# Three projections, their merge and a norm as token rows, on eight cores

## The chip, the cores and the metric

The kernel runs on the 8 cores of one Trainium2 chip. Each core computes 64 of the 512 output tokens, from all the weights, and no core waits for another. The metric is the device time of the slowest core in microseconds.

## The reference, cut to what is computed

```python
mod = silu(c) @ w_ada + b_ada                     # shift1, scale1, gate1, shift2, scale2, gate2
h = modulate(rmsnorm(x, g_norm1), shift1, scale1)
xr, gr, q, k, v, fl, mg = split(h @ w_in)
hr = rg_lru(causal_dwconv(xr))                    # 10 blocks of 128 channels
y_rnn = gelu(gr) * hr                             # 1280 wide
y_attn = forgetting_attention(q, k, v, log_sigmoid(fl + b))   # 8 heads of 128
g_r, g_a = split(sigmoid(mg))
merged = g_r * (y_rnn @ w_proj_rnn) + g_a * (y_attn @ w_proj_attn)
x = x + gate1 * (merged @ w_out)
h = modulate(rmsnorm(x, g_norm2), shift2, scale2)
gf, uf = split(h @ w_ffn_up)                      # 3072 wide each
x = x + gate2 * ((gelu(causal_dwconv(gf)) * uf) @ w_ffn_down)
return modulate(rmsnorm(x, g_final), shift_f, scale_f)
```
All is float32; the model is 1024 wide.

## The kernel before

A core needs 64 own tokens and, for the FFN's convolution, the two tokens before them (the halo), 66 in all. Most activations are kept with channels on the 128 partitions and tokens along the free dimension.

**The weight stream.** All weights but the second part of `w_ada` come in chunks of 1 MB (16 tiles of 128x128), in the order of `STREAM`: `ada1`, `xr`, `q`, `gr`, `kt`, `mg` (merge gates), `pr` (recurrent projection, 5 chunks), `v`, `pa` (attention projection, 4), `out` (4), then `uf` and `gf` in turn (12 each), then `down` (12). SP issues them one by one (line 464) into a ring of 9 slots. Ahead of each it waits until TensorE has read the chunk that was in the slot; what is behind it in SP's queue waits too. From `out` 3 on there are 7 more slots in memory that has come free. GpSimd issues the 24 chunks of the second part of `w_ada` on its own queue into two buffers, and VectorE sums them (lines 879 and 882).

**The order of work.** `panel_order` writes out by hand in which order TensorE fills its 8 PSUM banks; a bank is filled again once ScalarE or VectorE has drained the panel that was eight places ahead. The stages: `xr` and the gates of the recurrence tile by tile, `q`, `gr`, `qw` (q times the keys' weights), `mg`, scores `s`, transposes `p_t` of the probabilities, `pv` (probabilities times x, from `x_nat`), `o`, `pa`, `out`, the second norm, the FFN, `down`, the last norm.

**The projections `pr`, `pa` and `out`** (`project`, line 1252) keep a 128x128 weight tile stationary and move 96 columns, of which 66 are tokens. Their results have channels on partitions; VectorE multiplies them by the gates (`prg`, `pag`), adds them (`merged`), and adds the residual (`x1`, line 1157), with gate1 as a value per partition. The second norm sums squares over partitions with a matmul (line 1267); the rescaled `xn2` gets its shift on ScalarE (line 778) and becomes `h2`, which the FFN reads. `x1_rows` turns `x1` into rows for the last residual (line 1332).

**Rows.** Other products are made the other way round: the tokens are stationary and the weights move, 512 columns at a time. The 64 own tokens fill half of the array's columns, so that two matmuls (channels 0 to 511 and 512 to 1023) share it; the halo's fill a quarter, and four share it. `mg` and `gf` (`gate_chunk`, lines 1548 and 1554), `uf` and `down` (`product_rows`, line 1589) are such. The rows of `mg` are copied, turned by transposes (line 1598), the halo's with a matmul that also adds the quarters (line 1569), and then put through the sigmoid. `bcast` (lines 1320 and 1323) makes rows of a modulation vector, the same for every token.

`x_nat` and `x_own` are loaded once the scores are done, behind `pa` 1 in SP's queue.

Of the kernel before, what the change touches and what calls it, by code (L numbers as in the profile page):

```python
# [28 lines left out]
ALU = mybir.AluOpType  # L29
# [36 lines left out]
LATE = 7  # L66
ADA_RING = 2
# [6 lines left out]
ADA_AT_TILE = {4: 4, 6: 5, 8: 6}  # L74
# [23 lines left out]
V_END = V_BFG + 1  # L98
# [7 lines left out]
def panel_order():  # L106
# [7 lines left out]
    for t in range(NR):  # L114
        if t + 2 < NR:
            o += [("xr", t + 2, "A")]
        if t == 0:
            o += [("fl_rows", 0, "D")]
        if t in Q_AT_TILE:
            o += [("q", Q_AT_TILE[t], "A")]  # L120
        o += [("gate_r", t, "A"), ("gate_i", t, "A")]
        if t == 0:
            o += [("fl", 0, "D")]
        if t == 2:
            o += [("decay_q", 0, "D")]
        if t in ADA_AT_TILE:
# [11 lines left out]
    o += [("o", 1, "A"), ("pa", 0, "D"), ("pa", 1, "D"), ("bcast", 1, "D"),  # L138
          ("out", 0, "D"), ("out", 1, "D"), ("bcast", 3, "A"), ("ss2", 0, "D"), ("bcast", 2, "D"), ("x1_rows", 0, "A")]
# [27 lines left out]
LATE_FROM = CHUNK_NO["out", 3]  # L167

FIRST_OF_PAIR = {"v": 0, "pa": 2, "out": 4}


def slot_of(n):

    if n < LATE_FROM:
        return n % RING, n // RING
    late = n - LATE_FROM
    order = [(LATE_FROM + i) % RING for i in range(RING)]
    order = [RING, RING + 1] + order[:4] + [RING + 2, RING + 3] + order[4:] + [RING + 4, RING + 5, RING + 6]
    slot = order[late % (RING + LATE)]
    before = 0 if slot >= RING else sum(1 for m in range(LATE_FROM) if m % RING == slot)  # L180
    return slot, before + late // (RING + LATE)


def chunk_before(n):

    slot, load = slot_of(n)
    return next((m for m in range(n) if slot_of(m) == (slot, load - 1)), None)


def last_reader(name, c):  # L190

    last = TILES * c + TILES - 1
    return {"xr": ("xr", last // KD) if c else ("shift_xr", 0), "q": ("q", last // KD // HH),
            "ada1": ("ada_rows", c // 2), "gr": ("gr", 0 if last // KD < 7 else 1), "kt": ("qw", last // 4), "mg": ("mg_halo", 0),
            "pr": ("pr", last // NR // 4), "v": ("o", last // KD // HH), "pa": ("pa", last // KD // 4),
            "out": ("out", last // KD // 4), "gf": ("gf_halo", c // KD), "uf": ("uf", c // 4)}[name]


def build_program():
# [6 lines left out]
    x_own_in = dram("x_own", [P, KD, Q])  # L206
# [9 lines left out]
    row_in = dram("rows_in", [8, T])  # L216
# [3 lines left out]
    with ctx:  # L220
# [50 lines left out]
        def own(name, tiles, width=Q):  # L271
            return own_flat(name, tiles, width)[:, 0:tiles * width].rearrange("p (a b) -> p a b", a=tiles)
        streamed = {name: own_flat(name, n) for name, n in (("yatt", H), ("merged", KD))}
        own_kb += 2.25
        pag = own("pag", KD)
        streamed |= {name: own_flat(name, n) for name, n in (("q_t", H), ("yrnn", NR))}
        q_t, yatt, yrnn, merged = (streamed[name][:, 0:n * Q].rearrange("p (a b) -> p a b", a=n)
                                   for name, n in (("q_t", H), ("yatt", H), ("yrnn", NR), ("merged", KD)))
        gl, hr, gates = own("gl", NR), own("hr", NR), own("gates", 2 * KD)
        cum = at("cum", own_kb, [P, T])  # L280
        x_own = own("x_own_sb", KD)
        own_used = own_kb
        cum_q = at("cum_q", own_used, [P, P])
        cum_halo = at("cum_halo", own_used + 0.5, [P, TG])
        assert own_kb <= 102

        own_kb = 0
        x1, xn2 = own("x1", KD), own("xn2", KD)
        h2_flat, sq2_flat = own_flat("h2", KD), own_flat("sq2", KD)
        h2, sq2 = (a[:, 0:KD * Q].rearrange("p (k q) -> p k q", k=KD) for a in (h2_flat, sq2_flat))  # L290
        gate2_rows, shift_rows, gain_rows = (at(n, 10 + 2 * i, [P, T]) for i, n in enumerate(("gate2_rows", "shift_rows", "gain_rows")))
        assert own_kb <= 10
# [4 lines left out]
        y_rows = sq_rows  # L297
        own_kb = 32.25
# [4 lines left out]
        ms2, rs2, newton2 = (own(n, 1) for n in ("ms2", "rs2", "newton2"))  # L303
        assert own_kb <= 46.25
        uf_rows = [at(f"uf_rows{n}", 46.25 + 2 * n, [P, T]) for n in range(2)]
        gf_rows = [at(f"gf_rows{n}", 50.25 + 2 * n, [P, T]) for n in range(3)]

        mg_rows = [at(f"mg_rows{n}", kb, [P, T]) for n, kb in enumerate((90, 92, 74.25))]
# [10 lines left out]
        pick_halo = at("pick_halo", 130.3125, [P, TG])  # L319
        pick = at("pick", 130.5, [P, P])  # L320
# [3 lines left out]
        row_const = at("row_const", 205.75, [8, T])  # L324
# [3 lines left out]
        w_ring += [at(f"w_late{n}", kb, [P, CHUNK]) for n, kb in enumerate((66.25, 58.25, 109, 117, 76.25, 84.25, 92.25))]  # L328

# [15 lines left out]
        sum3, ms3, rs3, newton3 = (cols(1) for _ in range(4))  # L345
# [9 lines left out]
        w_loaded = [sem(f"w_loaded{n}") for n in range(RING + LATE)]  # L355
# [6 lines left out]
        mask_loaded, own_loaded, nat_loaded = sem("mask_loaded"), sem("own_loaded"), sem("nat_loaded")  # L362
# [21 lines left out]
        chunk_done = {name: sem(f"{name}_chunk_done") for name in ("mg", "gf")}  # L384
# [51 lines left out]
        def _(sp):  # L436
# [3 lines left out]
            for n, (name, c) in enumerate(STREAM):  # L440
# [27 lines left out]
                if (name, c) == ("pa", 1):  # L468
# [1278 lines left out]
```

## Time and profile before

| | |
|---|---|
| device time, 2 runs | 437.08 and 438.36 us, median 437.72 |
| the profiled execution's own time | 438.14 us |
| its span, slowest of 8 cores (core 1) | 436.5 us (the others 433.0 to 435.7) |
| TensorE, matmuls | 407.7 us busy, 93% |
| TensorE, weight loads | 249.7 us, 57% |
| VectorE | 215.6 us, 49% |
| ScalarE | 138.8 us, 32% |
| DMA | 123.44 MB, mean 283 GB/s over the span |

The span runs from the first to the last instruction of one core; the device time has 1.6 us around it. Matmuls are pipelined and their ends are modelled, so a stretch with TensorE at 100% may hold some slack. One float32 matmul shows as two records ("x8" is four matmuls). The granted clock is the share of 2.4 GHz that TensorE got.

### The profile page before, as it was taken

What the parts mean: (1) busy time and instruction counts of PE and PEld (TensorE: products, weight loads), DVE (VectorE), ACT (ScalarE), POOL (GpSimd) and SP (SyncE); (2) the same over time, 40 slices, a digit from 0 to 9 for tenths busy, and PEclk for the clock granted to TensorE, in tenths of its full rate; (3) what the DMA queues carried; (4) which work ended last, traced back from release to release, by engine and by line L of the source; (5) the groups of instructions that cost most, each with busy time, mean ns of one, the idle gap of its engine ahead of it and who ended that gap; (6) DMA issues with size and microseconds to landing.
All of it is one profiled execution on the core that took longest, in us unless ns stands there. A gap on an engine that the chain in (4) does not pass through costs nothing.

```text
span 436.5 us, 6707 instructions; the slowest of 8 cores (433.0 to 436.5 us)
## 1 busy us (share of the span) xinstructions
PE 407.7 (93%) x2276; PEld 249.7 (57%) x2276; DVE 215.6 (49%) x456; ACT 138.8 (32%) x231; POOL 23.7 (5%) x80
## 2 busy tenths in 40 slices
PE   1679999999999999999999989999999999999993
PEld 0234634444459999822787878888989422242330
DVE  0062766999899997643476642253010400028143
ACT  4141456957676892301330101010100300032220
POOL 6200000000000010000000100000000000000000
PEclk9969999999999999999999999999999699999998
DMA  7999999753636999999999999286999999999910
GB/s 220 315 332 346 341 344 335 252 189 119 210 143 229 289 306 308 342 340 348 343 341 342 326 298 331 80 267 223 321 309 336 332 333 339 354 342 348 337 80 24
DMA packets 18368, 123.44 MB, mean 283 GB/s; under 512 B 2056, under 2 KB 2568, under 8 KB 3872
## 3 DMA queue, kind: packets, MB, share of 16 engines
q1 hardware_dynamic: 14880, 97.86, 67.5%
q0 software_dynamic: 3456, 25.17, 16.8%
q8 instruction: 19, 0.31, 0.3%
q14 instruction: 13, 0.11, 0.1%
HBM read 122.75 MB, written 0.26 MB: 282 GB/s over the span
## 4 chain that ended last, share of the span: by engine, by line
PE 87%; DMA 7%; DVE 2%; issue 1%; SPq 1%; ACT 1%; DVEq 0%; ACTq 0%
PE ps L1252 19%; PE ps L1346 17%; PE ps L1589 10%; PE ps L1548 8%; PE ps L1475 7%; PE ps L1554 5%; DMA x_t_sb<-x_t 4%; PE ps L1356 4%; PE ps L1418 3%; DMA x_nat_sb<-x_nat 3%; PE ps L1453 2%; PE ps L1454 2%; PE ps L1455 2%; PE ps L1308 1%; DVE h_t L924 1%; PE ps L1598 1%
## 5 line engine op out<-in xcount | busy, mean ns | idle before, releaser
L882 DVE SCALAR_TENSOR_TENSOR acc<-ada_w,c_pad,acc 128x512 f32<-128x512 f32 x84 | 63.1, 751 | 12.3 <-DMA ada_w<-w_ada 4.6
L1346 PE MATMUL ps<-h_t,w_ring 128*128 128x512 f32 x128 | 58.1, 608 | 0.0
L1346 PEld LDWEIGHTS ps<-h_t,w_ring 128*128 128x128 f32 x128 | 24.6, 195 | 29.8 <-issue 29.8
L1252 PEld LDWEIGHTS ps<-h_t,w_ring 128*128 128x128 f32 x288 | 32.6, 192 | 1.0 <-issue 1.0
L1252 PE MATMUL ps<-h_t,w_ring 128*128 128x96 f32 x288 | 32.8, 275 | 0.0
L1185 DVE TENSOR_SCALAR cv<-gf,vec_sb 128x64 f32<-128x64 f32 x24 | 5.9, 307 | 51.7 <-ACT gf L796 51.7
L1475 PE MATMUL ps<-p_t,x_nat_sb 128*128 128x264 f32 x128 | 28.9, 387 | 2.1 <-DMA x_nat_sb<-x_nat 2.1
L1475 PEld LDWEIGHTS ps<-p_t,x_nat_sb 128*128 128x128 f32 x128 | 24.2, 190 | 6.2 <-issue 2.2
L532 POOL DMA_DIRECT2D ada_w<-w_ada x24 | 13.0, 540 | 253.8 <-DVE acc L882 226.3
L953 DVE SCALAR_TENSOR_TENSOR xc<-xr,vec_sb,xc 128x511 f32<-128x511 f32 (+2 forms) x30 | 22.5, 750 | 3.1
L1294 PE MATMUL ps<-w_ring,c_pad 128*32 128x512 f32 x64 | 10.9, 812 | 10.7 <-DMA w_ring<-w_ada 10.7
L1346 PE MATMUL ps<-x_t_sb,w_ring 128*128 128x512 f32 x32 | 16.8, 686 | 2.6 <-DVE x_t_sb L900 2.6
L1356 PE MATMUL ps<-xc,lru_w 128*128 128x512 f32 x40 | 19.0, 596 | 0.0
L1252 PEld LDWEIGHTS ps<-yrnn,w_ring 128*128 128x128 f32 x160 | 18.1, 192 | 0.9 <-issue 0.8
L1252 PE MATMUL ps<-yrnn,w_ring 128*128 128x96 f32 x160 | 18.2, 275 | 0.0
L1252 PE MATMUL ps<-pv,w_ring 128*128 128x96 f32 x128 | 14.7, 276 | 1.8 <-DVE pv L1098 1.8
L1252 PEld LDWEIGHTS ps<-pv,w_ring 128*128 128x128 f32 x128 | 14.4, 192 | 2.6 <-issue 2.6
L1548 PE MATMUL ps<-w_ring,h_t 128*64 128x512 f32 x64 | 15.5, 605 | 0.0
L1098 DVE TENSOR_SCALAR pv<-ps,small,mod 128x264 f32<-128x264 f32 x8 | 4.4, 552 | 22.1 <-PE ps L1475 22.1
L1308 PEld LDWEIGHTS ps<-ones,acc 128*128 128x128 f32 x80 | 10.7, 205 | 8.0 <-issue 8.0
L1252 PE MATMUL ps<-yatt,w_ring 128*128 128x96 f32 x128 | 14.5, 275 | 0.7 <-ACT yatt L757 0.7
L1548 PE MATMUL ps<-w_ring,h 128*64 128x512 f32 x64 | 15.1, 594 | 0.0
(253 smaller groups left out, 604.5 us busy)
## 6 DMA issues: line engine op xcount, KB each, us to landing
ada_w<-w_ada POOLq DMA_DIRECT2D x24, 1024.0 KB, 10.3
w_ring<-w_ada SPq DMA_DIRECT2D x8, 1024.0 KB, 16.2
w_ring<-w_mg SPq DMA_DIRECT2D x8, 1024.0 KB, 12.9
w_ring<-w_gf SPq DMA_DIRECT2D x8, 1024.0 KB, 10.9
w_ring<-w_down SPq DMA_DIRECT2D x7, 1024.0 KB, 18.7
w_late<-w_uf SPq DMA_DIRECT2D x6, 1024.0 KB, 11.7
w_ring<-w_uf SPq DMA_DIRECT2D x6, 1024.0 KB, 11.1
w_ring<-w_xr SPq DMA_DIRECT2D x5, 1024.0 KB, 33.6
```

Source lines behind the costliest of these rows:

```text
L532: pool.dma_start(ada_w[i % ADA_RING][:, :, :].rearrange("p k n -> p (k n)"), ada2_in[i])\
L882: ve.scalar_tensor_tensor(a, w[:, j], c_pad[:, k, 0:1], a, ALU.mult, ALU.add).then_inc(ada_part, 1)
L953: ins = ve.scalar_tensor_tensor(y_[:, d:T], x_[:, 0:T - d], tap(d), y_[:, d:T], ALU.mult, ALU.add)
L1252: ins = te.matmul(ps[:, bank, col:col + W], weight(name, tile0 + k), rhs(k), start=k == 0, stop=k == k_tiles - 1)
L1308: ins = te.matmul(ps[:, bank, j:j + W], a[:, P * j:P * j + P], ones[:, 0:W], start=True, stop=True)
L1346: ins = te.matmul(ps[:, bank, :], weight("xr", KD * t + k), rhs(k), start=k == 0, stop=k == KD - 1)
L1356: te.matmul(ps[:, bank, :], lru_w[:, 2 * t + which], xc[t % 3][:, :], start=True, stop=True)\
L1418: ins = te.matmul(ps[:, bank, Q * j:Q * j + W], weight("kt", KD * h + 4 * half + j), tiles_of(streamed["q_t"])(h), start=True, stop=True)
L1475: ins = te.matmul(ps[:, bank, 0:HQ], x_nat[:, kb, P * k:P * k + P], p_t[:, kb, HQ * half:HQ * half + HQ], start=kb == 0, stop=kb == NB - 1)
L1548: ins = te.matmul(ps[HALF * (r % 2):HALF * (r % 2) + OWN, own_banks[r // 2], :], gate_tokens[name](k, HALO, Q), w[:, cols:cols + T], start ...
L1554: ins = te.matmul(ps[TG * g:TG * g + TG, halo_bank, :], gate_tokens[name](k, 0, TG), w[:, T * g:T * g + T], start=c % KD == 0, stop=last)
L1589: ins = te.matmul(ps[HALF * s:HALF * s + OWN, bank, :], tokens(k), w[:, T * (2 * kk + s):T * (2 * kk + s) + T], start=k == 0, stop=k == k_ ...
```

## The change

- `pr`, `pa` and `out` are made as rows, chunk by chunk, with own and halo tokens apart (`row_chunk`); their weights are packed as for `uf`.
- `pr`'s chunks 0 to 2 stand before scores 2, 3 and 4 after scores 3; `pa`'s chunks 0 and 1 before `o` 1, 2 and 3 after it.
- The merge gates stay rows: the sigmoid reads the PSUM banks of `mg`, and `mg`, `mg_edge` and their transposes go. Merge, gate1, residual and sum of squares are done on rows. gate1 is made as rows by a fifth broadcast, in place of `ada` 4 and 5.
- Merged rows are turned for `out`: own tokens by transposes (`turn`), halo by `fold_edges`. `x1` comes out as rows, so `x1_rows` is no panel any more. `h2` is made by matmuls of these rows against a diagonal matrix of the norm's factors; ScalarE and VectorE drain half each and apply gain and shift.
- The four `q` chunks and `out` 0 get space of their own, used once (`OPENED`); `pa` 3 gets the first late slot. Each other chunk takes the slot that is read out first. `gr`, `pr`, `pa` and `out` now tell SP of every chunk read.
- Broadcast 0 stands after `p_t`, 3 and 2 around `out`; `mg` 0 stands before `s_parts`. `x_nat` is issued behind `pa` 2, and `x_rows` takes the place of `x_own`.

```diff
+SLOTS = RING + LATE + 5
-ADA_AT_TILE = {4: 4, 6: 5, 8: 6}
+ADA_AT_TILE = {8: 6}
+GATE1_AT_TILE = 5
...
-    o += [("mg_own", 0, "A"), ("mg_own", 1, "A"), ("mg_halo", 0, "A"), ("s_parts", 0, "A"), ("ada", 9, "D"),
-          ("mg", 0, "A"), ("mg", 1, "A"), ("mg_edge", 0, "A"), ("s", 0, "D"), ("s", 1, "D"), ("s", NT, "D"),
-          ("pr", 0, "D"), ("bcast", 0, "D"), ("s", 2, "D"), ("s", 3, "D"), ("pr", 1, "D")]
+    o += [("s_parts", 0, "A"), ("mg_own", 0, "A"), ("mg_own", 1, "A"), ("mg_halo", 0, "A"), ("ada", 9, "D"),
+          ("s", 0, "D"), ("s", 1, "D"), ("s", NT, "D"), ("s", 2, "D"), ("s", 3, "D"), ("pr_halo", 0, "D"), ("pr", 0, "D")]
     o += [("p_t", t, "D") for t in range(NT + 1)]
+    o += [("bcast", 0, "D")]
...
-    o += [("o", 1, "A"), ("pa", 0, "D"), ("pa", 1, "D"), ("bcast", 1, "D"),
-          ("out", 0, "D"), ("out", 1, "D"), ("bcast", 3, "A"), ("ss2", 0, "D"), ("bcast", 2, "D"), ("x1_rows", 0, "A")]
+    o += [("o", 1, "A"), ("pa_halo", 0, "D"), ("pa", 0, "D"), ("turn_edge", 0, "A"), ("bcast", 1, "A"), ("turn", 0, "A"),
+          ("turn", 1, "D"), ("bcast", 3, "A"), ("out_halo", 0, "D"), ("out", 0, "D"), ("out_edge", 0, "D"), ("bcast", 2, "A"),
+          ("ss2", 0, "D"), ("h2", 0, "A"), ("h2", 1, "D")]
...
+OPENED = {("q", 0): RING + LATE, ("q", 1): RING + LATE + 1, ("q", 2): RING + LATE + 2, ("q", 3): RING + LATE + 3,
+          ("pa", 3): RING, ("out", 0): RING + LATE + 4, ("gf", 0): RING + 1, ("gf", 1): RING + 2, ("uf", 2): RING + 3,
+          ("uf", 7): RING + 4, ("gf", 7): RING + 5, ("uf", 8): RING + 6}
...
+                    if slot in (RING + LATE, RING + LATE + 1):
+                        wait_panel(sp, "xr", 1)
+                        sp.wait_ge(hx_done, KD)
+                    elif slot in (RING, RING + LATE + 4):
+                        wait_panel(sp, "s", 3)
...
-            for i in range(2):
-                b = wait_panel(ve, "pa", i)
-                ve.tensor_tensor(pag[:, 4 * i:4 * i + 4], three(ps[:, b, 0:4 * Q], 4),
-                                 gates[:, KD + 4 * i:KD + 4 * i + 4], ALU.mult).then_inc(dve_drained, 1)
...
+            b = wait_panel(ve, "pa", 0)
+            ve.tensor_tensor(pag[:, :], ps[:, b, :], g_attn[:, :], ALU.mult).then_inc(dve_drained, 1)
+            wait_drained(ve, "pa", 0)
+            ve.tensor_tensor(prg[:, :], pag[:, :], prg[:, :], ALU.add).then_inc(rows_merged, 1)
...
+            b = wait_panel(ve, "out", 0)
+            ve.tensor_tensor(x1_rows[:, :], ps[:, b, :], gt1_rows[:, :], ALU.mult).then_inc(dve_drained, 1)
+            wait_drained(ve, "out", 0)
+            ve.wait_ge(x_rows_loaded, 16)
+            ve.tensor_tensor(x1_rows[:, :], x1_rows[:, :], x_rows[:, :], ALU.add).then_inc(x1_done, 1)
...
+            ve.tensor_reduce(ms2[:, 1:1 + HALO], ps[:, b, 1:1 + KD * HALO].rearrange("p (k q) -> p q k", q=HALO), AX_X, ALU.add)
+            ve.tensor_copy(ms2[:, 0:1], ps[:, b, 0:1]).then_inc(dve_drained, 1)
+            wait_drained(ve, "ss2", 0)
+            ve.tensor_scalar(ms2, ms2, 1.0 / D, EPS, ALU.mult, ALU.add).then_inc(ms2_done, 1)
+            rsqrt(ms2, rs2, newton2, root2)
+            ve.tensor_scalar(rs2_diag[:, :], ident[:, :], rs2[:, 0:1], None, ALU.mult).then_inc(diag2_done, 1)
...
+            def row_chunk(name, c, ks, tokens):
...
+                def own_rows():
+                    for kk, k in enumerate(ks):
+                        for s in range(2):
+                            ins = te.matmul(ps[HALF * s:HALF * s + OWN, own_bank, :], tokens[:, k, HALO:Q],
+                                            w[:, T * (2 * kk + s):T * (2 * kk + s) + T], start=c == 0 and kk == 0, stop=last and kk == 1)
+                    return ins
+
+                def halo_rows():
+                    for s in range(2):
+                        for kk, k in enumerate(ks):
+                            g = 2 * s + kk
+                            ins = te.matmul(ps[TG * g:TG * g + TG, halo_bank, :], tokens[:, k, 0:TG],
+                                            w[:, T * (2 * kk + s):T * (2 * kk + s) + T], start=c == 0, stop=last)
...
+            def run_h2(i):
+
+                bank = free_bank("h2", i)
+                te.wait_ge(diag2_done, 1)
+                for j in (2 * i, 2 * i + 1):
+                    ins = te.matmul(ps[:, bank, P * j:P * j + P], x1_rows[:, P * j:P * j + P], rs2_diag[:, :], start=True, stop=True)
+                ins.then_inc(panel_done, 1)
...
+            for name, i, _ in PANELS:
+                if (name, i) == ("s", 2):
+                    pr_chunks((0, 1, 2))
+                if (name, i) == ("o", 1):
+                    pa_chunks((0, 1))
```

## Rows read from the trace of the kernel before

**Rows 1.** Top of the page: the span and TensorE's busy time.
```profile
span 436.5 us, 6707 instructions; the slowest of 8 cores (433.0 to 436.5 us)
...
PE 407.7 (93%) x2276; PEld 249.7 (57%) x2276; DVE 215.6 (49%) x456; ACT 138.8 (32%) x231; POOL 23.7 (5%) x80
```

**Rows 2.** Stretches: length, busy us (instructions) per engine, granted clock, DMA share, GB/s.
```profile
100.00:120.00 20.00, 20.00 (x54) 9.41 (x53) 18.22 (x32) 14.26 (x20) 1.05 (x2) 1.00 0.48 168
260.00:280.00 20.00, 17.87 (x94) 15.50 (x95) 7.93 (x14) 2.29 (x4) 0.84 (x4) 1.00 0.69 234
340.00:360.00 20.00, 19.47 (x97) 7.63 (x98) 3.75 (x14) 3.76 (x12) 0.00 (x0) 0.83 1.01 335
360.00:380.00 20.00, 20.00 (x110) 5.18 (x108) 0.00 (x0) 0.60 (x1) 0.00 (x0) 1.00 1.00 347
```

**Rows 3.** Line 464 from 396.6 to 397 us: the last chunk's issue and landing.
```profile
L464 SPq DMA_DIRECT2D w_ring<-w_down x1: 328/328/328, 396.8 to 396.8; - x1
...
DMA to landing us min/median/max: 21.5/21.5/21.5
```

**Rows 4.** Chain that ended last, up to `pa`: start us, us, what.
```profile
121.19 0.86 PE ps L1308 x8
...
183.21 1.87 PE ps L1548 x8
185.07 1.00 PE ps L1554 x8
...
208.89 0.87 PE ps L1598 x8
209.77 0.79 PE ps L1569 x8
...
224.74 9.10 PE ps L1252 x80
233.84 1.00 PE ps L1320 x4
234.85 1.01 PE ps L1323 x4
...
248.18 12.90 DMA x_nat_sb<-x_nat
...
307.25 14.50 PE ps L1252 x128
```

**Rows 5.** Timeline, attention: start us, us, what, [idle before <-releaser].
```profile
251.10 0.48 DVE L1074 TENSOR_SCALAR prob<-prob,small 128x512 f32<-128x512 f32 x1
...
261.22 14.48 PE L1475 MATMUL ps<-p_t,x_nat_sb 128*128 128x264 f32 x64 [2.12 <-DMA x_nat_sb<-x_nat]
...
299.15 1.10 PE L1252 MATMUL ps<-pv,w_ring 128*128 128x96 f32 x8 [0.92 <-DVE pv L1098]
```

**Rows 6.** Chain that ended last, from `out` on.
```profile
323.76 12.68 PE ps L1252 x112
...
337.11 1.80 PE ps L1252 x16
...
346.13 1.71 PE ps L1332 x16
347.84 1.88 PE ps L1589 x8
...
412.98 15.62 PE ps L1589 x72
```

**Rows 7.** Timeline of the last norm.
```profile
428.69 0.69 DVE L1211 TENSOR_TENSOR x_rows<-ps,gate_rows 128x512 f32<-128x512 f32 x1 [8.22 <-PE ps L1589]
...
431.21 0.35 PE L1649 MATMUL ps<-small,pair 128*128 128x1 f32 x2 [2.63 <-ACT sq_rows L831]
...
433.38 0.88 DVE L1222 SCALAR_TENSOR_TENSOR sq_rows<-xg_rows,small,shift_rows 128x256 f32<-128x256 f32 x2 [0.18 <-DVE small L853]
```

**Rows 8.** A stretch of core 5, with columns as in rows 2.
```profile
210.00:212.00 2.00, 2.00 (x4) 1.15 (x4) 0.00 (x0) 0.00 (x0) 0.00 (x0) 0.50 1.00 369
```

More of the change, by code:

```diff
@@ L166, with slot_table @@
 CHUNK_NO = {key: n for n, key in enumerate(STREAM)}
-LATE_FROM = CHUNK_NO["out", 3]
-FIRST_OF_PAIR = {"v": 0, "pa": 2, "out": 4}
-def slot_of(n):
[L174 to L181, printed above, removed]
+ROW_CHUNKS = {"pr": 5, "pa": 4, "out": 4}
+OPENED = {("q", 0): RING + LATE, ("q", 1): RING + LATE + 1, ("q", 2): RING + LATE + 2, ("q", 3): RING + LATE + 3,
+          ("pa", 3): RING, ("out", 0): RING + LATE + 4, ("gf", 0): RING + 1, ("gf", 1): RING + 2, ("uf", 2): RING + 3,
+          ("uf", 7): RING + 4, ("gf", 7): RING + 5, ("uf", 8): RING + 6}
+def slot_table():
+    table, turn, loads = [], [], [0] * SLOTS
+    for n, key in enumerate(STREAM):
+        before = None
+        if n < RING:
+            slot = n
+        elif key in OPENED:
+            slot = OPENED[key]
+        else:
+            before = turn.pop(0)
+            slot = table[before][0]
+        table.append((slot, loads[slot], before))
+        loads[slot] += 1
+        if slot < RING + LATE:
+            turn.append(n)
+    return table
+SLOT_TABLE = slot_table()
+def slot_of(n):
+    return SLOT_TABLE[n][:2]
 def chunk_before(n):
-    slot, load = slot_of(n)
-    return next((m for m in range(n) if slot_of(m) == (slot, load - 1)), None)
+    return SLOT_TABLE[n][2]
 def last_reader(name, c):
     last = TILES * c + TILES - 1
[L193 to L196, printed above, removed]
+    return {"xr": ("xr", last // KD) if c else ("shift_xr", 0), "ada1": ("ada_rows", c // 2), "kt": ("qw", last // 4),
+            "v": ("o", last // KD // HH), "uf": ("uf", c // 4)}[name]
 def build_program():
@@ L575, in _ @@
             wait_panel(pool, "s", 3)
-            clear(streamed["yatt"], H * Q)
-            clear(streamed["merged"], KD * Q)
             for half in range(2):
@@ L1160, in _ @@
[L1160 to L1167 removed]
+            b = wait_panel(ve, "pa_halo", 0)
@@ L1261, in h_own @@
                 return h_flat[:, T * k + Q0:T * k + Q0 + W]
-            def sum_of_squares(name, squares, width, ready, ks=range(KD)):
-                bank = free_bank(name, 0)
-                for k in ks:
-                    ready(k)
-                    ins = te.matmul(ps[:, bank, 0:width], ones[:, :], squares(k), start=k == 0, stop=k == KD - 1)
-                if KD - 1 in ks:
-                    ins.then_inc(panel_done, 1)
             def run_ss1():
@@ new lines, in pr_chunks, with pa_chunks, out_chunks @@
+            def pr_chunks(cs):
+                te.wait_ge(yrnn_done, 2)
+                for c in cs:
+                    row_chunk("pr", c, (2 * c, 2 * c + 1), yrnn)
+            def pa_chunks(cs):
+                for c in cs:
+                    wait_drained(te, "o", c // 2)
+                    row_chunk("pa", c, (2 * c, 2 * c + 1), yatt)
+            def out_chunks():
+                wait_drained(te, "turn_edge", 0)
+                for c in range(4):
+                    if c % 2 == 0:
+                        wait_drained(te, "turn", c // 2)
+                    row_chunk("out", c, (c, c + 4), merged)
@@ new lines, in fold_edges, with run_turn_edge @@
+            def fold_edges(name, rows):
+                bank = free_bank(name, 0)
+                te.wait_ge(edge_step, 6)
+                for j in range(FR):
+                    ins = te.matmul(ps[:, bank, 4 * j:4 * j + 4], rows[:, P * j:P * j + P],
+                                    edge_pair[:, :, :].rearrange("p s q -> p (s q)"), start=True, stop=True)
+                ins.then_inc(panel_done, 1)
+            def run_turn_edge(_):
+                te.wait_ge(rows_merged, 1)
+                fold_edges("turn_edge", prgh)
```

366 lines of the change are left out of this document (199 added, 167 removed).

## The prediction

> **What bounds the kernel now.** I read the page's top first [rows 1]: TensorE is busy for 407.7 of 436.5 us, and nothing else comes near it. A busy TensorE is not yet the bound, so the next view is the engines and the DMA by stretch [rows 2]: in the recurrent stage TensorE has no gap while the DMA engines are half idle (0.48), around the attention it loses about two of 20 us and the DMA is at 0.69, and from 340 us on both are full, at 335 to 347 GB/s. In such a place either could set the end. The last weight chunk decides it [rows 3]: issued at 396.8 us, it lands 21.5 us later, at 418.3. The last down projection reads nine chunks in 15.62 us [rows 6], 1.74 each, so the last one is first read at 412.98 + 8 x 1.74 = 426.9. It has waited 8.6 us. So TensorE sets the end, and the weight stream stands 8.6 us behind it as the next bound: TensorE time saved ahead of the FFN counts in full for 8.6 us, and beyond that only if the stream comes earlier too.
>
> **The thirteen chunks.** As before, a chunk of `pr`, `pa` or `out` is 16 small matmuls with the weight tile stationary and 96 moving columns. `pr`'s two and a half chunks take 9.10 us [rows 4], 3.64 each; `pa`'s four 14.50 [rows 4], 3.63; `out`'s four 12.68 + 1.80 [rows 6], 3.62. As rows the tokens are stationary and the weights move, 512 columns at a time: four matmuls for the own tokens and four for the halo. The trace doesn't show this for these products, but the merge gates are made exactly so: 1.87 us for the four own ones, 1.00 for the four halo ones [rows 4], 2.87 a chunk. The lower bound is the down projection's rate for the own part, 1.74 [rows 6], so 2.74; the upper bound is no overlap between the halves and quarters of the array, under the rivals. I take 2.87, since the order of half and quarter is that of the gates.
>
> By the Trainium skill (TensorEngine Tiling (Array Packing), Key Properties) changing the tiling mode drains TensorE, and a row chunk changes it twice. The gates pay this too: four own matmuls take 1.87 between halo blocks [rows 4] against 1.74 in the down projection, which never changes mode [rows 6]. By the rule's price read so, 0.13 us a chunk, it is in the 2.87 already; without it the sum would be 1.7 us lower.
>
> **The sum along TensorE**, stretch by stretch:
> - Recurrent stage: two gate1 sums (0.86 each [rows 4]) go, one broadcast of gate1 as rows comes; its like takes 1.00 + 1.01 [rows 4]. +0.3. ScalarE's new copy of it lies where VectorE is busy 18.22 of 20 us [rows 2] and TensorE waits for nothing; its lead there hides the copy. Uncovered it costs about what VectorE needs for as many values, 0.7 [rows 7].
> - Merge gates: the sigmoid now reads the rows, so eight transposes and the edge fold go: 0.87 + 0.79 [rows 4]. -1.7.
> - Ahead of scores 2 and 3: 9.10 of `pr` and 2.01 of broadcast 0 become three chunks, 8.6. -2.5.
> - End of scores to the first `pv` matmul: now 248.18 to 261.22, 13.0 us, of which 2.12 is a wait for `x_nat` [rows 5], whose transfer takes 12.9 us from the end of the scores [rows 4]. The work there is 9.1 + 1.8. Afterwards it is two chunks (5.7), the transposes of p (1.8) and broadcast 0 (2.0), 9.6. If `x_nat` still takes 12.9 the stall only grows; alone its 2 MB need 6.2 us at 340 GB/s. The queue ahead of it will be shorter (below). I take 10.5, ends 9.6 and 13.0. -2.5. The softmax is no rival to it: VectorE's last normalisation ended 3.4 us after the scores (251.58 [rows 5]), and two chunks still cover 5.7.
> - `pa` chunks 0 and 1 stand between the last `pv` and `o` 1 and cover its wait of 0.92 for VectorE [rows 5]. -0.9. `pa` itself: 14.50 to 11.5. -3.0.
> - New before `out`: edge fold (0.8), four transposes (half of 0.87), and broadcast 3 moved up from behind `out` (1.0). +2.2. They cover VectorE's two multiply-and-add pairs and both copies of the turned rows; uncovered these are about 3 us.
> - `out` with its share of the sum of squares, from 323.76 to 337.11 + 1.80 [rows 6]: 15.15 to 11.5. -3.7.
> - End of `out` (338.91) to the first FFN matmul (347.84 [rows 6]): 8.9 us. New chain: multiply, add, square with its sum, matmul, square root, four small VectorE steps. The last norm of the kernel is that same chain [rows 7]: down ends at 428.60, its norm matmul starts at 431.21, and the scaled rows begin at 433.38, 4.8 us after. Added are broadcast 2, which holds TensorE 0.2 longer, the halo's sum of squares and two more small VectorE steps (0.8), the diagonal (0.3), two matmuls against it and ScalarE's first copy (1.2): 7.3. The four matmuls replace `x1_rows` (1.71 [rows 6]), which is off the path. But TensorE is idle for some 3 us there. It has a granted clock of 0.83 over these 20 us now [rows 2], that is 1.2 instead of 2.4 GHz for 6.8 us, most of it over broadcasts that nobody waited for. Afterwards part of it will lie over FFN chunks; every us of it there costs half a us. I take 2.0 (ends 0 and 3.4). +0.4.
>
> Sum: 0.3 - 1.7 - 2.5 - 2.5 - 0.9 - 3.0 + 2.2 - 3.7 + 0.4 = -11.4 us. The FFN's own work is unchanged.
>
> **Does the weight stream follow?** The sum exceeds 8.6, so it must. The four `q` chunks go to space outside the ring, and so `kt` can load as the recurrent stage frees slots, while the DMA is at 0.48. That takes 4 MB, 4 x 3.1 us at 340 GB/s, out of the saturated stretch behind it, and shortens the queue ahead of `x_nat`. At the end of the scores `pa` 3 and `out` 0 start at once in space of their own. Followed through the new slot table: SP's last stop is `gf` 6, which waits for the read of `uf` 0, at about 336. Everything before it has landed by then, and `gf` 6 to `down` 11 are 23 chunks, 71 us: 407. Then the last chunk is needed at 415.5. Slack 8, nothing lost.
>
> So the profiled execution's 438.14 us (span 436.5 and 1.6 around it) become 426.7, and the median of the runs, 437.72, is 0.4 lower than that execution: **426.3 us**, a ratio of 0.974.
>
> **Rivals.**
> 1. *The stream does not come earlier.* Then the last chunk lands at 418.3 as now [rows 3], its 1.74 us of matmuls end at 420.0 where they end at 428.6 now: 8.6 off, 429.1 us. For it: the DMA is full from 340 us on. Against it: the idle shares of [rows 2] ahead. 0.12.
> 2. *The clock.* Light stretches of TensorE can lower it: on core 5 it is at 0.50 from 210 us [rows 8], behind the transposes and folds of the gates, where core 1 has none. The new 4.2 us between `pa` and `out` are of that kind, and so is broadcast 0 with the transposes of p. Each such stretch costs up to 3.4 us, and the slowest of eight cores counts: 429.7 with one, 433 with two. Against it: the gates' own light stretch is shortened. 0.15.
> 3. *Slower: the row chunks don't reach the gates' rate.* In `pr`, `pa` and `out` each chunk has two token tiles and changes mode again. If neither halves nor quarters overlapped, eight matmuls at 0.93 (half of what a pair takes, 1.87 [rows 4], doubled) are 7.5 us, and 13 x 4.6 = 60 us are added. Without any gain stands the change at a chunk of 2.87 + 11.4/13 = 3.75 us, and it is 2% slower from 4.4. Here the page's rule on the drain would work; by the gates' row it costs 0.13. With all other ways to lose: 0.08.
> 4. *Better:* no `x_nat` stall (-0.9), own matmuls at 1.74 (-1.7), FFN at full clock (-2.0): 421.7. 0.12.
> My forecast, 424 to 429, has the remaining 0.53.
>
> **Numbers.** The forecast is 426.3. Its own range is 424 to 429; with the better case's end and one to two clock stretches it is 421.5 to 432. About 2% (8.8 us) is what a measurement of this kernel can tell from no change; the limit is 429.0. Forecast and better case give 0.65 for faster, and a little of rival 1, whose time is at the limit: 0.66. Same: rivals 1 and 2 nearly whole, 0.26. Slower: 0.08.
>
> **What would show it.** The groups of `yrnn`, `yatt` and `merged` at 2.87 us a chunk; no transposes of gate rows; `pv` starting about 10 us after scores 3, with or without a wait for `x_nat`; no wait before `o` 1; 7 us from `out` to `uf` 0; the granted clock there and between `pa` and `out`; the last chunk's landing near 407 and 8 us of slack. The forecast is wrong if a chunk takes over 3.2 us, if TensorE waits for a weight chunk in the down projection, or if the norm's chain is longer than 10 us.

## The result, and the profile after

| | before | changed kernel |
|---|---|---|
| device time, median | 439.44 us (42 runs) | 437.45 us (43 runs) |
| ratio | | 0.9958, 95% interval 0.9944 to 0.9973 |
| span of the profiled execution, slowest core | 436.5 us (core 1) | 435.4 us (core 7) |
| the other cores | 433.0 to 435.7 us | 427.7 to 433.3 us |

Eleven of the 42 executions, twelve of the 43 and all of a first round of e5 to e8 (not shown) were disturbed, with the cores of one die or both at a lower clock, and took 450 us or more; the medians in the table count them, the ratios and every figure below leave them out.

The change makes the kernel 0.4% faster; 426.3 us was forecast, a ratio of 0.974. The top of the page, beside [rows 1]:

```profile
span 435.4 us, 6235 instructions; the slowest of 8 cores (427.7 to 435.4 us)
...
PE 405.4 (93%) x2044; PEld 210.8 (48%) x2044; DVE 216.7 (50%) x454; ACT 142.2 (33%) x231; POOL 23.6 (5%) x77
```

A tenth of TensorE's matmul records are gone (2276 to 2044), and it is busy for only 2.3 us less. The chain of waits of core 7 shows why; it answers to [rows 4] and [rows 6] (start us, us, what):

```profile
186.68 12.36 DMA ada_w<-w_ada
...
233.98 12.57 DMA ada_w<-w_ada
...
253.13 1.46 PE ps L1512 x8
254.59 1.90 PE ps L1373 x4
256.49 1.91 PE ps L1376 x4
258.39 15.34 PE ps L1523 x64
...
298.28 0.99 PE ps L1560 x8
299.27 1.87 PE ps L1552 x8
...
315.98 1.03 PE ps L1592 x8
317.00 1.00 PE ps L1373 x4
318.01 1.71 PE ps L1376 x4
319.72 1.05 PE ps L1608 x4
320.76 1.90 PE ps L1373 x4
322.67 3.61 PE ps L1552 x8
326.28 1.87 PE ps L1560 x8
...
334.88 1.87 PE ps L1552 x8
...
342.84 2.04 PE ps L1625 x8
344.89 3.61 PE ps L1697 x8
...
412.02 15.63 PE ps L1697 x72
```

Three things are to be seen. A row chunk takes 0.99 + 1.87 = 2.86 us, as forecast. From 182 us to the softmax the chain no longer runs through TensorE: it runs through the loads of `w_ada` and their sums; of these loads the first and the last of four stand here. And the same lines come at two prices: four matmuls of L1552 take 1.87 or 3.61 us, L1373 1.00 or 1.90. The stretches say why (length, busy us and instructions of each engine, granted clock, DMA share, GB/s):

```profile
120.00:140.00 20.00, 20.00 (x107) 13.78 (x106) 18.37 (x32) 14.38 (x21) 1.05 (x2) 1.00 0.47 161
140.00:160.00 20.00, 20.00 (x170) 19.04 (x169) 18.22 (x32) 17.29 (x24) 1.58 (x3) 1.00 0.46 148
...
254.00:260.00 6.00, 6.00 (x17) 2.43 (x17) 4.09 (x9) 0.00 (x0) 0.00 (x0) 0.50 1.02 309
...
320.00:328.00 8.00, 8.00 (x24) 1.63 (x22) 0.49 (x2) 1.46 (x4) 0.00 (x0) 0.50 1.02 317
...
342.00:348.00 6.00, 5.16 (x16) 2.79 (x18) 2.44 (x10) 1.29 (x4) 0.00 (x0) 0.51 0.09 37
```

A granted clock of 0.50 is 1.2 of 2.4 GHz. The kernel before had a stretch of it behind `out` [rows 2]; now two more lie at 254 and 320 us. The last of these rows also shows the DMA engines standing idle (0.09) just ahead of the FFN.

Around the end of the scores, core 7's timeline:

```profile
242.42 0.39 PE L1503 MATMUL ps<-h_lo,qw_hi 128*128 128x512 f32 x1
...
252.03 0.63 PE L1512 MATMUL ps<-ident,prob 128*128 128x128 f32 x4 [2.62 <-DVE prob L1115]
253.13 0.92 PE L1512 MATMUL ps<-ident,prob 128*128 128x128 f32 x4 [0.48 <-DVE prob L1115]
```
```profile
246.72 0.49 DVE L920 TENSOR_SCALAR acc<-ada_w,c_pad 128x512 f32<-128x512 f32 x1 [4.97 <-PE ps L1560]
247.31 2.46 DVE L923 SCALAR_TENSOR_TENSOR acc<-ada_w,c_pad,acc 128x512 f32<-128x512 f32 x3
249.69 0.74 DVE L1106 SCALAR_TENSOR_TENSOR prob<-ps,small,mask_sb 128x512 f32<-128x512 f32 x1
...
252.50 0.49 DVE L1115 TENSOR_SCALAR prob<-prob,small 128x512 f32<-128x512 f32 x1
```

The scores are done at 242.8, and VectorE takes up the softmax of the last of them at 249.7: ahead of it in VectorE's order stands the sum of `w_ada` block 18, which idles 4.97 us (the profile names TensorE's L1560, which isn't what it needs) until that block's last load lands at 246.6, the chain's 233.98 + 12.57.

The last weight chunk, against [rows 3], and the matmuls that read it:

```profile
L501 SPq DMA_DIRECT2D w_late<-w_down x1: 328/328/328, 395.8 to 395.8; - x1
...
DMA to landing us min/median/max: 27.8/27.8/27.8
```
```profile
425.73 1.89 PE L1697 MATMUL ps<-w_late,act 128*64 128x512 f32 x8
```

It lands at 423.6, 2.1 us ahead of its use.

**The ledger**, core 7 of after against core 1 of before, the slowest of each. Every stretch runs from one end on TensorE to the next:

| stretch | forecast | measured | difference |
|---|---|---|---|
| to the end of the scores (248.1, now 242.8) | -3.9 | -5.3 | -1.4 |
| to the first `pv` matmul (13.1, now 15.6) | -2.5 | +2.5 | +5.0 |
| to the end of `pa` (60.5, now 57.5) | -3.9 | -3.1 | +0.8 |
| to `out` (2.0, now 6.8) | +2.2 | +4.8 | +2.6 |
| `out` (15.15, now 14.1) | -3.7 | -1.1 | +2.6 |
| to `uf` 0 (8.9, now 8.1) | -1.6 | -0.8 | +0.8 |
| FFN and `down` (80.8, now 82.8) | +2.0 | +2.0 | 0 |
| sum | -11.4 | -1.0 | +10.4 |

The forecast's +0.4 between `out` and `uf` 0 is split here into its two parts, -1.6 for the chain and +2.0 for the clock. The 1.4 us in the first row come ahead of anything that the change touches on TensorE: by the first `xr` steps, at 52 us, it is 1.6 us earlier. The first load of x lands 0.7 us sooner (at 23.1 for 23.8 us), and the first 24 matmul records behind it take 12.33 us for 13.19. Cores 0 and 6, at 427.7 and 428.3 us, came out well below the rest: `out` kept its clock on the one, and `pv` started 11.0 us after the scores on the other.

### The profile page after: what moved, and what is told of

Same layout as the page of the kernel before. It is cut to its first block, busy times and chain, and to the rows that moved or that the text cites. A ratio compares the mean times of both kernels' runs of the same rounds, so it can differ in the third digit from the quotient of the medians.

```text
span 435.4 us, 6235 instructions; the slowest of 8 cores (427.7 to 435.4 us)
## 1 busy us (share of the span) xinstructions
PE 405.4 (93%) x2044; PEld 210.8 (48%) x2044; DVE 216.7 (50%) x454; ACT 142.2 (33%) x231; POOL 23.6 (5%) x77
## 4 chain that ended last, share of the span: by engine, by line
PE 74%; DMA 15%; DVE 6%; issue 2%; ACT 1%; SPq 1%; DVEq 0%; ACTq 0%; POOLq 0%
PE ps L1390 17%; DMA ada_w<-w_ada 11%; PE ps L1312 11%; PE ps L1697 10%; PE ps L1523 7%; PE ps L1658 5%; DMA x_t_sb<-x_t 4%; PE ps L1400 4%; PE ps L1552 4%; PE ps L1464 3%; PE ps L1666 3%; DVE acc L923 2%; PE ps L1560 2%; PE ps L1373 2%; PE ps L1376 1%
## 5 line engine op out<-in xcount | busy, mean ns | idle before, releaser
L1390 PEld LDWEIGHTS ps<-h_t,w_ring 128*128 128x128 f32 x128 | 24.7, 194 | 31.1 <-issue 31.1
L1523 PE MATMUL ps<-p_t,x_nat_sb 128*128 128x264 f32 x128 | 29.8, 395 | 0.0
L1346 PE MATMUL ps<-w_ring,c_pad 128*32 128x512 f32 x64 | 11.1, 827 | 10.4 <-DMA w_ring<-w_ada 10.4
L1312 PEld LDWEIGHTS ps<-h_t,w_ring 128*128 128x128 f32 x160 | 18.1, 192 | 0.5 <-issue 0.5
L1312 PE MATMUL ps<-h_t,w_ring 128*128 128x96 f32 x160 | 18.2, 275 | 0.0
L920 DVE TENSOR_SCALAR acc<-ada_w,c_pad 128x512 f32<-128x512 f32 x12 | 5.8, 481 | 23.2 <-DMA ada_w<-w_ada 18.2
L1697 PE MATMUL ps<-w_ring,h 128*64 128x512 f32 x64 | 17.2, 664 | 0.0
L1312 PEld LDWEIGHTS ps<-pv,w_ring 128*128 128x128 f32 x128 | 14.4, 192 | 2.3 <-issue 2.3
L1312 PEld LDWEIGHTS ps<-h_t,w_once 128*128 128x128 f32 x128 | 14.5, 192 | 0.5 <-issue 0.5
L1312 PE MATMUL ps<-h_t,w_once 128*128 128x96 f32 x128 | 14.6, 275 | 0.0
L1464 PE MATMUL ps<-q_t,w_ring 128*128 128x96 f32 x128 | 14.5, 275 | 0.0
## 6 DMA issues: line engine op xcount, KB each, us to landing
w_ring<-w_ada SPq DMA_DIRECT2D x8, 1024.0 KB, 15.6
w_late<-w_gf SPq DMA_DIRECT2D x6, 1024.0 KB, 14.4
```

What stands on the lines that cost most here:

```text
L1312: ins = te.matmul(ps[:, bank, col:col + W], weight(name, tile0 + k), rhs(k), start=k == 0, stop=k == k_tiles - 1)
L1390: ins = te.matmul(ps[:, bank, :], weight("xr", KD * t + k), rhs(k), start=k == 0, stop=k == KD - 1)
L1464: ins = te.matmul(ps[:, bank, Q * j:Q * j + W], weight("kt", KD * h + 4 * half + j), tiles_of(q_flat)(h), start=True, stop=True)
L1523: ins = te.matmul(ps[:, bank, 0:HQ], x_nat[:, kb, P * k:P * k + P], p_t[:, kb, HQ * half:HQ * half + HQ], start=kb == 0, stop=kb == NB - 1)
L1697: ins = te.matmul(ps[HALF * s:HALF * s + OWN, bank, :], tokens(k), w[:, T * (2 * kk + s):T * (2 * kk + s) + T], start=k == 0, stop=k == k_ ...
```

## The experiments

Each starts from the changed kernel unless it says otherwise. Theories: **A**, the softmax stands behind a sum that waits for its load; **B**, `x_nat`'s transfer holds `pv`; **C**, light stretches of TensorE lower its clock and the work behind pays; **D**, taking `q` out of the ring brings nothing. "Typical core" is the median span over all cores and runs: 435.4 us for the kernel before, 432.1 for the changed one (32 runs). The times of the kernel before beside the experiments were 440.3 to 440.7 us.

### e1: the sum behind the softmax

```
-            ada_sum(18)
             scores_max(3)
 ...
             bcast_rows(0, gate2_rows)
+            ada_sum(18)
             ada_sum(19)
```

> The changed kernel, with VectorE's sum 18 of the second part of w_ada behind the softmax of scores 3 instead of ahead of it. Theory A (softmax behind a sum that waits for its load): in the changed kernel scores 3 end at 242.88 us, VectorE takes them up at 249.69, TensorE waits 2.62 + 0.48 us before the transposes of p and its clock falls behind that. With the sum moved VectorE takes scores 3 up within 1 us of their end, these waits go, and the first pv matmul comes 13.1 us after scores 3 (x_nat's transfer) instead of 15.5: 2 to 3 us faster than the changed kernel, ratio to the kernel before 0.989 to 0.992. Rival B (x_nat is what counts, as on cores 0, 4 and 6, which waited 1.2 to 3.8 us for it and not for the softmax): the wait moves from the softmax to x_nat, the clock still falls, ratio 0.994 to 0.997, as the changed kernel.

Ratio 0.9898 (0.9857 to 0.994), typical core 430.1 us. The waits for `prob` are gone on all eight cores. On core 1 TensorE now waits once, for the other cause:

```profile
251.24 1.08 PE L1376 MATMUL ps<-acc,ones 128*64 128x512 f32 x4
256.96 5.62 PE L1523 MATMUL ps<-p_t,x_nat_sb 128*128 128x264 f32 x12 [4.64 <-DMA x_nat_sb<-x_nat]
```

From the end of the scores to `pv` the median of the cores is 13.1 us, where it was 14.0. So A is shown, but it was only one of two releases: with it gone TensorE waits 0.6 to 4.8 us for `x_nat`, which takes 10.3 to 14.4 us from its issue. On cores 0, 4 and 6 of the changed kernel `x_nat` was the only wait already, 1.2 to 3.8 us.

### e2: and `x_nat` one place earlier in SP's queue

```
-                if (name, c) == ("pa", 2):
+                if (name, c) == ("pa", 1):
                     wait_panel(sp, "s", 3)
```

> The run before this one and x_nat issued ahead of pa 2 in SP's queue, as in the kernel before the change, instead of behind it. Theory A+B (two waits in one place): with one MB less ahead of it x_nat lands about 3 us sooner, 10 us behind scores 3 instead of 13.1, and pv starts 10 to 11 us behind them; 3 us faster than with the sum moved alone, ratio 0.982 to 0.987. Rival (the transfers of w_ada on the other queue take the share that comes free): x_nat still takes 12 to 13 us and the ratio is that of the run before this one within 0.002.

Two executions, 430.8 and 432.0 us, so no ratio with an interval; typical core 427.3. From the end of the scores to `pv` the median is 10.4 us, on core 0 it is 9.9, with nothing waited for and the clock full:

```profile
249.61 1.08 PE L1376 MATMUL ps<-acc,ones 128*64 128x512 f32 x4
250.73 1.57 PE L1523 MATMUL ps<-p_t,x_nat_sb 128*128 128x264 f32 x6
```
```profile
246.00:252.00 6.00, 5.96 (x36) 3.58 (x35) 4.30 (x9) 0.00 (x0) 0.00 (x0) 1.00 0.99 363
```

One chunk less ahead of `x_nat` in the queue takes 2.7 us off its transfer (median 10.2 for 12.9). So B is shown too. The kernel before issues it at this place; it was the change itself that put it behind one chunk more. By the Trainium skill (DMA: Bandwidth & Descriptors, Issuing engines are not separate DMA queues) transfers run on the same 16 DMA engines and interleave, whichever engine issued them. The traces fit this: while SP's chunks and GpSimd's `w_ada` loads keep the share at 1.0, the 2 MB of `x_nat` take 8 us at the least and 20 at the most over all these runs.

### e4: `q` back in the ring, the rows kept

```
-OPENED = {("q", 0): RING + LATE, ("q", 1): RING + LATE + 1, ("q", 2): RING + LATE + 2, ("q", 3): RING + LATE + 3,
-          ("pa", 3): RING, ...
+OPENED = {("pa", 3): RING, ...
```

> The changed kernel with the four q chunks back in the ring. Theory D (they bring nothing): from mg 5 on each chunk waits for the same read in both tables, mg 5 for kt 0, so the 4 MB that come earlier at 84 to 105 us only leave the DMA idle at 140 to 160 (share 0.46 there against 1.00 in the kernel before). The time is that of the changed kernel within 0.3%: ratio 0.993 to 0.999. Rival (the step of the prediction: 4 MB are taken out of the full stretch and the stream is 12 us ahead): without them x_nat and the last weight chunk come later, TensorE waits in the down projection, ratio 1.005 or more.

Ratio 1.0009 (0.9987 to 1.0031), typical core 436.8, between the two ranges. D falls: `x_nat` takes 14.4 to 19.9 us and lands at 259.5 to 262.8, where it landed at 252.8 to 257.8; from the scores to `pv` the median is 17.7 us. Core 7:

```profile
261.56 1.66 PE L1522 MATMUL ps<-p_t,x_nat_sb 128*128 128x264 f32 x3 [7.91 <-DMA x_nat_sb<-x_nat]
...
325.25 1.94 PE L1551 MATMUL ps<-w_once,merged 128*64 128x512 f32 x8
```

The rival's other half doesn't come: the FFN with `down` takes 82.2 to 82.7 us, as in the changed kernel (82.2 to 82.8), so no wait for a chunk was added there. The kernel before has its `x_nat` at 254.0 to 261.1. What TensorE saves ahead of that place only makes it wait longer there, unless the transfer comes sooner too. Without the `q` move the rest of the change brings nothing; but this rest holds `x_nat` one place later in the queue, which e2 prices at 2.7 us, so it isn't shown that the rows alone bring nothing. The last line above, and those like it on four other cores, are taken up under e3.

### e3: dense matmuls between `pa` and `out`

```
             def run_bcast(i):
+                if i == 1:
+                    fill("bcast", 1, 1)
+                if i == 3:
+                    fill("bcast", 3, 1)
 ...
+            def fill(name, i, n):
+                bank = free_bank(name, i)
+                for _ in range(n):
+                    te.matmul(ps[:, bank, :], x_nat[:, 0, T:T + P], x_nat[:, 0, 0:T], start=True, stop=True)
```

Its result is overwritten.

> The changed kernel with two more dense matmuls (128x512, results never read) in the light stretch between pa and out, one ahead of broadcast 1 and one ahead of broadcast 3. They cost 1.7 us of TensorE. Theory C (the light stretch lowers the clock): in the changed kernel the granted clock is 0.50 from 318.5 to 328.7 us and out's four chunks take 14.1 us instead of 11.5. With the fill the clock stays at 1.00, out takes 11.5, the stretch ahead of it 5.9 instead of 6.8: 3 us faster than the changed kernel, ratio 0.987 to 0.990. Rival (the clock falls for another reason, or the end is set by the weight stream, whose last chunk was only 2.3 us ahead of its use): out still takes 14 us or the time is only 1.7 us longer, ratio 0.996 to 1.001.

Ratio 0.9926 (0.9897 to 0.9954), between the two ranges. `out` takes 11.4 us on all eight cores; in the changed kernel it takes that on core 0 alone, 13.2 to 13.6 on six and 14.1 on core 7. Core 1:

```profile
315.72 1.10 PE L1594 MATMUL ps<-x_nat_sb 128*128 128x512 f32 x2
316.76 1.07 PE L1377 MATMUL ps<-row_const,ident 10*64 10x512 f32 x4
317.76 1.94 PE L1380 MATMUL ps<-acc,ones 128*64 128x512 f32 x4
...
320.54 1.38 PE L1594 MATMUL ps<-x_nat_sb 128*128 128x512 f32 x2
...
322.86 1.94 PE L1556 MATMUL ps<-w_once,merged 128*64 128x512 f32 x8
```

On this core the clock fell all the same (1.94 at 317.76 is the half rate) but was back before `out`. The stretch costs 4.7 us at full clock (core 0 of the changed kernel) and 6.5 with the two fills: they cost 1.8 us, 0.9 each. From the end of `pa` to the end of `out` it is 17.9 us on six cores and 19.5 on the two where the clock fell early, against 19.2 or 19.3 on cores 1 to 6 without. The net gain on the typical core is not shown: it is at 433.1, with 2.2 to 4.7 us of waits ahead of `pv`, and the ratio's interval just meets that of the changed kernel.

One core against eight makes more of the fills than there is. Without them, and with the work between `pa` and `out` unchanged, `out` takes 11.4 us on six cores in e1, five in e2, five in e4, four in e5 and six in e11; with the changed kernel's one that is 27 of 48. With fills (e3, e8, e9, e12) it is all 32. So C is shown for this place, in that dense work keeps the clock for `out`; but the same light stretch loses it only on some cores. Kept without a fill, stretch and `out` take 16.1 us, lost 19.2, with two whole fills 17.9 or, where the clock fell early, 19.5: against the average of the 48 (17.5) the fills bring nothing.

### e6: broadcasts 1 and 3 ahead of `o` 1

```
-    o += [("o", 1, "A"), ("pa_halo", 0, "D"), ... ("bcast", 1, "A"), ("turn", 0, "A"), ("turn", 1, "D"), ("bcast", 3, "A"), ...
+    o += [("bcast", 1, "A"), ("bcast", 3, "A"), ("o", 1, "A"), ("pa_halo", 0, "D"), ... ("turn", 0, "A"), ("turn", 1, "D"), ...
```

> The kernel of e6_bcast_early once more. Theory C: the stretch between pa and out shrinks to 3.5 to 4.5 us, out takes 11.4 us on six or more of the eight cores in place of one, a ratio of 0.989 to 0.994. Rival: out stays at 13.2 us, 0.995 to 0.998.

Ratio 0.9935 (0.9907 to 0.9963), typical core 433.4. The stretch shrinks to 3.2 us, but `out` is at 11.4 on only three cores, 12.7 to 13.1 on the others: neither theory's figure. Core 2 shows what the broadcasts had covered:

```profile
320.89 0.64 PE L1608 MATMUL ps<-ident,prg 128*128 128x128 f32 x4 [0.61 <-DVE prg L1191]
322.30 3.63 PE L1552 MATMUL ps<-w_once,merged 128*64 128x512 f32 x8 [0.77 <-ACT merged L810]
```

Light work went and 1.4 us of new waits came. (The wait of 0.74 us for `o` 1's copy, ahead of `pa` 2, stands in the changed kernel as well.)

### e5: the slots one chunk on

```
-          ("uf", 7): RING + 4, ("gf", 7): RING + 5, ("uf", 8): RING + 6}
+          ("gf", 6): RING + 4, ("uf", 7): RING + 5, ("gf", 7): RING + 6}
```

> The kernel of e5_slots once more, since the chip of that call disturbed nearly every run. Theory W (the stream's stop at gf 6 doesn't set the end): DMA engines full over 340 to 350 us, the last chunk lands at 411 to 419 us, a ratio of 0.993 to 0.998, as without the edit (0.996). Rival: the stream sets the end in part, 0.985 to 0.990.

Ratio 0.9929 (0.9906 to 0.9952), typical core 433.4. On core 7 the idle DMA stretch is filled:

```profile
342.00:348.00 6.00, 5.54 (x18) 2.88 (x20) 2.25 (x8) 1.29 (x4) 0.00 (x0) 0.50 1.01 336
```

The last chunk lands at 414.4 there, 9 us earlier, and over all cores at 405.9 to 418.8. The FFN and `down` take as long as before (82.8), so the stream was not the bound. The ratio is a little under that of the changed kernel (0.9944 to 0.9973), with intervals that meet, and the typical core is 1.3 us above its: no difference is shown.

### e7, e8, e11: the moves together

e11 is e2 + e5. e7 adds e6's order, e8 e3's fills instead.

> The sum behind the softmax, x_nat issued at pa 1 and the slots, without any fill and with the broadcasts where the changed kernel has them. It tells what of the gain of e8_all_fill_b is due to the waits. Theory A and B (most of it is): 431.5 to 434, a ratio of 0.981 to 0.986, out at 13.2 us on some cores. Theory C (the fill does most): 0.987 or more.

> The kernel of e7_all_bcast once more: the sum behind the softmax, x_nat at pa 1, the slots, the early broadcasts. If the losses are separate they add: pv starts at 250 to 255 us, out takes 11.4 us on most cores, 428 to 431 us, a ratio of 0.973 to 0.980. If the stream is the next bound: TensorE waits for chunks in the down projection, 0.981 or more.

> The kernel of e8_all_fill once more: as e7_all_bcast_b with one dense matmul ahead of broadcasts 1 and 3 in place of moving them. Theory C: out at 11.4 us on most cores, 429 to 432 us, 0.975 to 0.983, 0.5 to 1.5 us above e7_all_bcast_b; if moving the broadcasts only moves the clock loss elsewhere, below it.

e11: 0.9813 (0.9773 to 0.9852), typical core 426.7, `out` at 11.4 us on six cores. e7: 0.9849 (0.9783 to 0.9915) from two executions, 427.5, five cores. e8: 0.9822 (0.9779 to 0.9864), 427.5, eight cores. The counts of cores are those with `out` at 11.4 us. e7's ratio lies above its range, e8's and e11's in theirs. The three can't be told apart, so the fills pay for themselves at most; most of the gain is the waits'.

### e9, e10, e12: the clock of the norm

e9 is e8 with two dense matmuls in the norm, while TensorE waits for the diagonal; e10 is e8 with the fills ahead of `out` at half width; e12 has both.

```
+                if i == 0:
+                    te.matmul(ps[:, bank, :], ident[:, :], x1_rows[:, :], start=True, stop=True)
+                    te.matmul(ps[:, bank, :], ident[:, :], x1_rows[:, :], start=True, stop=True)
                 te.wait_ge(diag2_done, 1)
```

> As e8_all_fill_b, and in the norm ahead of the FFN TensorE makes two dense matmuls of x1_rows (128x512) while it would wait 2.56 us for the diagonal; their result is overwritten by the turned rows. Theory C for this place: that wait is what lowers the clock (0.50 from 330 us on, over the four matmuls against the diagonal and the first FFN chunk); with TensorE at work there the h2 matmuls take about 1.0 us in place of 2.05, the first FFN chunk 1.87 in place of 3.16, and the time falls by 1.5 to 2.5 us against e8_all_fill_b (432.1), a ratio of 0.976 to 0.979. Rival: the transposes and folds around it are light too and the clock falls anyway, so the time stays at 0.982 or gets worse by the fill's 0.2.

> As e8_all_fill_b, with the two dense matmuls between pa and out at half their width (256 columns). In e8_all_fill_b each takes 0.9 us, so that the stretch is 6.5 us where it would be 4.7 at full clock. If half of it still keeps the clock, the stretch is 5.6 us, out 11.4 on all cores and the time 0.9 us lower than that of e8_all_fill_b, a ratio near 0.980; if not, out is at 13.2 on some cores again and the ratio at 0.983 to 0.986.

> Half fills between pa and out, as in e10_half_fill, and the fill in the norm, as in e9_norm_fill. If the two act apart, the time is lower than with either, 428.5 to 430.5, a ratio of 0.973 to 0.978: with the waits and the clock losses gone the changed kernel comes within 2 to 4 us of the 426.3 forecast. If the norm's fill brings nothing, it is e10_half_fill's.

On core 0 of e9 the wait shrinks from 2.6 to 0.7 us, and the clock stays up:

```profile
336.28 1.13 PE L1637 MATMUL ps<-rs_diag,x_rows 128*128 128x128 f32 x8 [0.74 <-DVE rs_diag L1218]
337.61 2.03 PE L1709 MATMUL ps<-w_ring,h 128*64 128x512 f32 x8 [0.20 <-ACT h L822]
```
```profile
334.00:338.00 4.00, 3.06 (x14) 1.67 (x14) 1.93 (x11) 1.73 (x6) 0.00 (x0) 1.00 1.02 344
```

From `out` to `uf` 0 it is 7.4 us instead of 8.1 on six cores (all but 2 and 5), and the FFN with `down` takes 80.9 on all eight, where e8 has 81.8 to 82.5. The typical core comes to 425.9, 1.6 us under e8; the device time doesn't show it, with 0.9807 (0.9743 to 0.9871). e10 has two executions, 0.9811 (0.9748 to 0.9873), and can't tell half fills from whole ones. e12 is at 0.9818 (0.9757 to 0.9879), with a typical core of 425.9 and, in the profiled execution, single cores at 421.5 to 427.5. The ratios of e9 and e12 lie above the ranges expected of them: what the typical core gained, the slowest did not.

## Why the prediction was wrong

**Right.** The chunk at 2.87 us: 2.86. The gates' turns: -1.7, and -2.5 for `pr` ahead of the scores, both to 0.1 us once the earlier start is taken off. No wait ahead of `o` 1. The own matmuls stayed at 1.87, not the 1.74 of rival 4. The FFN's clock loss of 2.0 us: 82.8 for 80.8, and e9 shows it as the clock's by taking it away. Rival 3 fell; no run tells what part of 2.87 is a drain between tiling modes. The norm's chain was undersized by 0.8 us: it is 8.1 on all cores, and 0.7 of that is the clock again (e9).

**Wrong, first: "The softmax is no rival to it."** The step took the end of the normalisation, 3.4 us after the scores, as a distance that moves with the scores. In the kernel before VectorE summed block 18 from 245.25 to 248.30, under the last scores, and was free when these ended. That sum hangs on a load of GpSimd's queue, which did not come earlier (its last part landed at 246.6, where it was 245.2). The scores came 5.3 us earlier, and the sum stayed. The last normalisation ends at 253.0, 10.2 us after the scores. e1 takes this away. On cores 0, 4 and 6 the second step was the one that counted.

**Second: 10.5 us from the scores to `pv`.** The forecast weighed 12.9 us for `x_nat` against 6.2 for 2 MB alone and went for a shorter queue. The transfer took 10.8 to 14.3 us. The step left out that the change issues `x_nat` behind `pa` 2 and no more behind `pa` 1, which makes the queue ahead of it longer by one chunk; e2 measures that at 2.7 us. The `q` move does shorten it, by 4 us or so at this place (e4), but only against a kernel whose scores end as early. The lower end, 9.6, is the work alone, and e2's core 0 comes near it, at 9.9. With the clock at half over broadcast 0 (1.90 + 1.91 for 2.0) the step is 5.0 us off, half of the whole miss; 0.8 more, ahead of `pa`'s end, is the same low clock over the first `pv` matmuls.

**Third: the stretch between `pa` and `out`, and `out` itself.** The 4.2 us are 4.7 at full clock, but 6.0 on most cores and 6.8 on core 7, and `out` then pays 1.8 to 2.7 us more than its 11.4. Together 5.2 us on core 7, of which 4.8 are the clock's (2.1 + 2.7). This is rival 2, which the forecast named with its place and its price of up to 3.4 us each and gave 0.15; its case with two such stretches was 433 us. In this execution it came ahead of `out` on seven of eight cores, and at both places on four (1, 2, 5 and 7); on core 7 it cost more than its price. The sum itself had priced a light stretch of 4 to 7 us at full clock twice, while it put 2.0 us on the one behind `out`. That was the inconsistency: the row which bore out the one [rows 2] bore on all three.

**Fourth: "Does the weight stream follow?"** The last chunk was put at 407 us with a slack of 8; it lands at 423.6 with 2.1. The idle time wasn't filled but moved: `kt` loads earlier, and then the DMA share is 0.46 from 140 to 160 us, where it was 1.00 in the kernel before. And `gf` 6 does wait for `uf` 0's read, as followed, but that read ends at 348.5, not at 336, while the DMA engines have nothing to do for six us. It cost nothing (e5): TensorE was late enough. The forecast's slack of 8 was too large by itself: from the end of `uf` 0's read to the last landing it is 75 us, where 71 were forecast, and the last chunk's matmuls start 77.2 us behind that read, where 79.5 were. Whether the stream would have bound a TensorE 11.4 us earlier, no run tells, as `uf` 0's read would have come earlier too. So rival 1 was nearer the truth on the stream and still not the reason for the time.

Taken together, with both waits and the clock losses lowered the typical core gains 9.7 us (435.6 to 425.9, e12), against 11.4 forecast. The device time gains less than the 2.6% forecast, 1.8%, since the slowest of eight cores counts: on the mean it lies 3.1 us above the median core of its run in the kernel before and 4.8 us in e12, where what is left of stalls and low clock falls on one core or another.

## What to carry to other kernels

When work ahead of a joint gets shorter, list every other thing that meets there (in each engine's own order, what stands ahead of it and which load that hangs on) with its absolute time, and see which stays put: time saved ahead of a fixed arrival is only waited for. Cost any new stretch of small matmuls at both clock levels, and add the work behind it at the lower one, wherever a like stretch of the same trace shows it. Dense matmuls put into a wait of TensorE kept the clock at no cost on six of eight cores (e9); put into a stretch without idle time each cost its full 0.9 us, and with the waits gone the versions with and without them could not be told apart (e8, e11). And count on how many cores a clock loss falls over several executions before a remedy is priced: in one it was seven of eight, over six it was 21 of 48.

## What was not expected of the hardware

- TensorE's clock fell in stretches in which it never idled: from 320 to 328 us it is busy 8.00 of 8 us at 0.50, behind broadcasts with 10 rows, 4-column folds and transposes; its last idle time was 0.74 us, ahead of 310.2. The Trainium skill (TensorE: Matmul & The Clock Gate, Why this matters for your kernels) advises against idle gaps between bursts of matmuls. The norm agrees: with its gap of 2.6 us filled the clock stays at 1.00 (e9). Ahead of `out` there is no gap, and the measurement decides: light work alone can lower it.
- The same light stretch keeps its clock on one core and loses it on the next, and the count differs between executions: `out` at full clock on 1, 4, 5, 5, 6 and 6 of 8 cores. It doesn't simply follow the stall ahead of `pv`: e4, with the longest (17.7 us from the scores to `pv`), has five cores, e11, with the shortest waits (up to 1.3 us), six. What decides it stays open.
- The profiled cores of the changed kernel differ by 7.7 us in span, those of the kernel before by 3.5, for the same instructions on each.
